# The input's squares in buffers of their own, added on VectorE in one run, and the statistics placed between the middle modulation blocks

## The edit

All 15 squares get room of their own (tile 0 in ACC, tiles 1 to 7 in a new buffer SQI); ScalarE makes the eight of X, then the eight of Y, before it splits s4. VectorE adds all seven other tiles into ACC before it splits s4. The means of ACC are taken in one group ahead of s7, the spread ahead of s11, and the transposition of the scale's rows (`turn_rows`) moves from s11 to s12. ScalarE splits s4 and s5, loads the root's table, splits s6 to s9, takes the root, copies the scale's rows, and then splits s10 to s16. Seven uses of the rotating scratch buffers fall away, so that the later ones shift their places. MS and LAMV move in SBUF.

```diff
-    squares("in")
...
-    MS = at("MS", OAL, 2048)
-    LAMV = at("LAMV", OAH + 16384, 256)
...
+    MS = at("MS", OAH + 16384, 2048)
+    SQI = at("SQI", OAL, 5376)
+    LAMV = at("LAMV", OAL + 21504, 256)
...
+    def sq_in(m):
+
+        return SQI[:, (m - 1) * 768:m * 768] if m else ACC[:, :]
...
             for s, (ch, k) in enumerate((ch, k) for ch in (1, 0) for k in range(8)):
+                if s == 7:
+                    q.wait_ge("consts")
+                    means("f00", ACC, 6, ("acc", "in", 7), True, True, ("acc read", "f00"), into=7)
+                if s == 12:
+                    turn_rows(0, 8, 8)
                 if s == 11:
-                    turn_rows(0, 8, 8)
-                if s == 12:
-                    squares("f00")
-                    last_squares("f00")
-                if s == 14:
                     xs = norm("f00")
...
+        def square_in(m, y):
+
+            if y:
+                q.wait_ge("y", "in", m)
+                e.activation(sq_in(m)[:, 512:768], Y(m), ACT.Square).then_inc(*did("act_done", ("sq", "in", m)))
+            else:
+                q.wait_ge("x", "in", m)
+                e.activation(sq_in(m)[:, 0:512], X(m), ACT.Square).then_inc(*did("act_done", ("sqx", "in", m)))
...
         stream(4)
-        for m in range(8):
-            square("in", m)
-            stream(5 + m)
-            if m == 6:
-                rows(1, 0)
-                rows(1, 1)
+        for y in range(2):
+            for m in range(8):
+                square_in(m, y)
+        stream(6)
         prepare(ACT.Sqrt, "sqrt", "f00")
-        stream(13)
+        stream(10)
         root("f00", 6)
+        rows(1, 0)
+        rows(1, 1)
         stream(17)
...
-            e.tensor_tensor(ACC[:, 0:NT], ACC[:, 0:NT], G(use), ALU.add).then_inc(*did("dve_done", ("acc", "in", m), ("gdone", use)))
+            e.tensor_tensor(ACC[:, 0:NT], ACC[:, 0:NT], sq_in(m), ALU.add).then_inc(*did("dve_done", ("acc", "in", m)))
...
         stream(4)
-        for m in range(1, 7):
-            stream(4 + m)
+        for m in range(1, 8):
             square_sum(m)
-        stream(13)
+        stream(10)
         inverse("f00", 6)
         stream(14)
         first_modulation(0)
```

More of the change, by code:

```diff
@@ L189, in program @@
     FM = at("FM", OHH, 16384)
-    MS = at("MS", OAL, 2048)
-    LAMV = at("LAMV", OAH + 16384, 256)
-    LMS = at("LMS", OAH + 16384 + 1024, 128)
+    MS = at("MS", OAH + 16384, 2048)
+    SQI = at("SQI", OAL, 5376)
+    LAMV = at("LAMV", OAL + 21504, 256)
+    LMS = at("LMS", OAL + 21504 + 1024, 128)
     QKV = [[at(f"QKV{s}{i}", OAH + 16384 + s * 16384 + i * 8192, 2048, R) for i in range(2)] for s in range(2)]
@@ L1053, in square @@
                     q.wait_ge("tile", ("vt", 7))
-                elif up != "in":
+                else:
                     q.wait_ge("acc read", up)
@@ L1676, in square_sum @@
         def square_sum(m):
-            use = ("sq", "in", m)
             q.wait_ge("sq", "in", 0)
@@ L1701, in scaled @@
                 use = ("n", st, k)
-                q.wait_ge("gdone", GBEFORE[use])
+                if GBEFORE[use]:
+                    q.wait_ge("gdone", GBEFORE[use])
                 for s, (src, c, d, kind) in enumerate(spans):
```

## The computation

```
def rms_norm(x, g):
    x32 = x.astype(jnp.float32)
    y = x32 * lax.rsqrt(jnp.mean(x32 * x32, axis=-1, keepdims=True) + EPS)
    return (y * g.astype(jnp.float32)).astype(x.dtype)

def modulate(h, shift, scale):
    return h * (1 + scale) + shift

def ada_params(cond, w_mod, b_mod):
    m = jax.nn.silu(cond) @ w_mod + b_mod
    ...
        mx = ada_params(c, w_mod[i], b_mod[i])
        x = x + 0.5 * mx[2] * swiglu(modulate(rms_norm(x, norm_g[i, 0]), mx[0], mx[1]),
                                     ffn1_w_gu[i], ffn1_w_d[i])
        ...
            y = y + 0.5 * my[2] * swiglu(modulate(rms_norm(y, norm_g[i, 0]), my[0], my[1]),
                                         ffn1_w_gu[i], ffn1_w_d[i])
```

## Where the time went without the edit

| | us |
|---|---|
| median of three runs | 3676.62 (3670.2 to 3682.5) |
| profiled execution, its own time | 3669.41 |
| its span | 3667.6 |
| TensorE matmuls busy | 3510.7 (96%) |
| VectorE busy | 1904.5 (52%) |
| ScalarE busy | 1258.9 (34%) |
| TensorE in the chain that ended last | 85% |

### Profiler output for the unedited kernel

The page is one execution under the profiler, slowest core; times in us unless marked ns, Lnnn a source line. Parts: engine busy times, 40 slices in busy tenths (PEclk is TensorE's granted clock), DMA queues, the critical chain, the costliest instruction groups (busy, mean ns, idle before and its releaser), DMA issues.

```text
span 3667.6 us, 40452 instructions
## 1 busy us (share of the span) xinstructions
PE 3510.7 (96%) x17074; PEld 2882.4 (79%) x17074; DVE 1904.5 (52%) x2633; ACT 1258.9 (34%) x1783; POOL 342.0 (9%) x196
## 2 busy tenths in 40 slices
PE   7999998999889999999999999989999998999998
PEld 5888887788768887888787888766788876678887
DVE  6434344566646454644344333586664548656464
ACT  5313123344433222322233222334442432344242
POOL 1212001111100000000000000420100033010001
PEclk8999999999989999999999999989999999999998
DMA  5323241111016353635213232210232222013321
GB/s 225 121 87 127 97 147 51 35 35 35 29 64 205 126 197 98 203 126 168 95 59 102 92 99 97 84 54 6 74 105 98 92 78 79 6 52 105 97 98 58
DMA packets 95941, 348.83 MB, mean 95 GB/s; under 512 B 10768, under 2 KB 11280, under 8 KB 95248
## 3 DMA queue, kind: packets, MB, share of 16 engines
q1 hardware_dynamic: 94464, 343.07, 28.0%
q10 hardware_dynamic: 1296, 3.18, 0.2%
HBM read 344.11 MB, written 2.10 MB: 94 GB/s over the span
## 4 chain that ended last, share of the span: by engine, by line
PE 85%; DVE 9%; ACT 3%; issue 1%; POOL 1%; DMA 0%; SPq 0%; ACTq 0%; DVEq 0%; POOLq 0%
PE PS L352 84%; DVE CAC L2059 2%; ACT G L1225 1%; DVE ST L1865 1%; PE PS L428 1%; DVE WL L1598 1%; DVE X L2038 1%; DVE PTL L1848 1%; ACT WH L1033 0%; POOL SM L2354 0%; ACT PTH L1206 0%; DVE X L2035 0%; DMA FM<-wst 0%; DVE HL L2043 0%; DVE G L1705 0%
## 5 line engine op out<-in xcount | busy, mean ns | idle before, releaser
L352 PE MATMUL PS<-HH,WH 128*128 128x512 f32 (+1 forms) x3120 | 1192.0, 382 | 32.9 <-DVE HL L1714 14.2
L352 PE MATMUL PS<-HL,WH 128*128 128x512 f32 (+1 forms) x3120 | 1176.0, 377 | 0.0
L352 PE MATMUL PS<-HH,WL 128*128 128x512 f32 (+1 forms) x3120 | 1172.4, 376 | 0.0
L1598 DVE TENSOR_TENSOR WL<-RAW,WH 128x1024 fp32r<-128x1024 f32 x462 | 582.6, 1267 | 754.5 <-ACT WH L1033 754.3
L1033 ACT ACTIVATE WH<-RAW 128x1024 fp32r<-128x1024 f32 x496 | 522.2, 1056 | 1132.8 <-PE PS L352 1119.3
L352 PEld LDWEIGHTS PS<-HH,WH 128*128 128x128 f32 x3120 | 593.7, 190 | 149.5 <-DVE HL L1714 16.5
L352 PEld LDWEIGHTS PS<-HL,WH 128*128 128x128 f32 x3120 | 593.6, 190 | 109.6 <-issue 5.5
L352 PEld LDWEIGHTS PS<-HH,WL 128*128 128x128 f32 x3120 | 592.5, 190 | 108.4
L352 PE MATMUL PS<-AH,WH 128*128 128x512 f32 x1392 | 526.7, 378 | 1.7 <-DVE WL L1598 1.7
L352 PE MATMUL PS<-AL,WH 128*128 128x512 f32 x1392 | 524.1, 377 | 0.0
L352 PE MATMUL PS<-AH,WL 128*128 128x512 f32 x1392 | 522.9, 376 | 0.0
(11 more groups left out here) (284 smaller groups left out, 3276.1 us busy)
## 6 DMA issues: line engine op xcount, KB each, us to landing
RAW<-wst SPq DMA_DIRECT2D x624, 512.0 KB, 3.4
FM<-wst SPq DMA_DIRECT2D x16, 512.0 KB, 14.4
X<-xT SPq DMA_DIRECT2D x1, 2048.0 KB, 10.7
out<-X SPq DMA_DIRECT2D x8, 256.0 KB, 2.0
Y<-yT SPq DMA_DIRECT2D x1, 1024.0 KB, 12.7
PTF<-cb SPq DMA_DIRECT2D x1, 1024.0 KB, 16.3
PTF<-cb ACTq DMA_DIRECT2D x1, 1024.0 KB, 4.8
HM<-sg ACTq DMA_DIRECT2D x4, 256.0 KB, 3.8
```

Source lines behind the costliest of these rows:

```text
L352: return e.matmul(o, l, r, start=start, stop=stop)
L1598: e.tensor_tensor(lo, raw_block(s), f32(hi), ALU.subtract).then_inc(*did("dve_done", ("wlo", b)))
```

## A guess before measuring

Start of the large matmuls bound by VectorE's splits and sums, then TensorE's means; later sums and s10 against unbroken splits and one means group fewer put it at 54 to 57 us (-2 to +1), likeliest 3675.5 us, range 3668 to 3683.

## Measured

The edit hardly moved the run time (-0.18%).

The changed kernel takes 3668.03 us (median of 20 runs, 3664.44 to 3676.03), the kernel before in the same comparison 3676.39 us (median of 20, 3668.83 to 3682.86). The ratio is 0.9982, 95% interval 0.9975 to 0.9989: faster by 0.18%, within the 0.3% band, and the interval leaves out 1.

The account below looks back on a forecast made before the run.

Parts of the forecast that it names:

- the effect is how far the start moves: Start of the large matmuls, 55.90 us before: nothing later changes but scratch buffers' places, so its shift, -2 to +1 us, is everything.
- The forecast of no change beyond 0.3%: Whole kernel: chance 0.92 of within 0.3%, 0.04 of faster and 0.04 of slower by over 0.3%.
- the delay of s4 is given back by the splits without sums: VectorE: s4's split starts 6 us later, given back as s4 to s9 have no sums between; six splits end near 33.6.
- The squares of Y: ScalarE, after the X squares end at 18.8 us: eight of 0.42 us each, ending near 22.2 us.
- the statistics and the spread after the change: Second means group (2.70 us) gone, root earlier; s10 split near 37 us, spread (2.51) and transposition in turn ahead of s12.
- the 8.35 us of the chain ahead of the root: TensorE from 33.27 us in the kernel before: taken as its means, with splits from s13 on waiting behind the root.
- The way to the other side: s4 held back, TensorE idle 12 to 27 us, then at lower clock; twelve blocks slip, costing 5 to 8 us, near 3683.

## Review

### Why the prediction was right in its band and its range, and where it fell short

Here s0 to s15 are the sixteen weight blocks of the first modulation in their order; VectorE and ScalarE split each of them in two parts before TensorE can use it.

**Right: the effect is how far the start moves.** It was said that nothing behind the start of the large matmuls changes but the places of scratch buffers, so that the whole effect is the shift of that start. The next long stretch of TensorE in the chain, near 636 us, begins 581.89 us behind the start before and 581.93 us behind it after, and 581.6 to 582.0 us in all eleven traces of this case: the shift comes through whole as far as that. Over all runs the change is worth 4.6 us of 3675.6, and the traced starts lie 4.1 us apart in the mean. That the scratch buffers' places carry no time is less sure. Turning the ring of these buffers in the kernel before changed its time by a ratio of 1.0002 (0.9991 to 1.0014), but the changed kernel with its ring turned back was 2.0 us slower than unchanged (24 runs against 31), with a standard error of 1.0. The forecast of no change beyond 0.3% held. The time forecast was 3675.5 us with a range of 3668 to 3683; the measured median of 3668.03 us lies 0.03 us inside it, which is luck; the mean of all 31 runs of the changed kernel, 3670.1 us, lies 2.1 us inside.

**Wrong in part: the delay of s4 is given back by the splits without sums.** The forecast had the seven sums from 19.5 to 26.2 us and the split of s4 at 26.2, six us later than before, with the splits to s9 done at 33.6. These times came: the trace shows sums from 19.18 us, the split of s4 at 26.43 us, and the split of s9, 32.46 plus 1.23, done at 33.69. But they give back only 4 of the 6.5 us. Before, the split of s9 was done at 31.22 us, so the changed kernel is still 2.5 us behind there. The rest is won behind it: VectorE had to wait 4.9 us for the root before, and 0.5 us after. The squares of Y were done at 20.9 us and not at 22.2: seven squares of 512 columns took 3.73 us together, 0.53 us each in a row, while a single one takes 0.63, and the forecast had added up single ones. It moved nothing, since the sums start after the second Y square. The Trainium skill, ScalarE: Activation LUTs, What ACT_TABLE_LOAD costs, says that ACTIVATEs issued back to back overlap by about 93 ns; the trace agrees with 0.63 less 0.53.

**Wrong in size: the statistics and the spread after the change.** The forecast had -2 to +1 us for the start and took -1; it moved by -2.35 us between the first two traces and by -4.1 us in the mean of all. The term that was mis-sized is TensorE's stretch around s10 to s13: it was priced with the durations of the kernel before, 2.51 us for the spread, with ScalarE's split of s10 near 37 us, the split of s15 done at 46.5 to 49 us and the large matmuls at 54 to 57. Those durations belong to the low clock. After the change the means took 1.39 us and the spread 1.50, s10 was split on ScalarE from 35.80, s15 was done on VectorE at 46.1, and the large matmuls began at 53.55, 53.17, 53.45 and 52.78 us in four traces. The forecast also called the 8.35 us of the chain ahead of the root TensorE's means; the means are 4.5 us of it, from 37.08 to 41.61 us, and the blocks s10 and s11 with the transposition the rest.

**Wrong: one trace of the kernel before stood for all.** The forecast compared with a start of 55.90 us. Traced again, the same kernel started its large matmuls at 58.88 us, and with only its scratch ring turned at 57.30. The difference lies in one stretch, the 48 matmuls of s10, the transposition, s11 and the two groups of means, that hold the chain ahead of the root: 8.35, 11.82 and 9.84 us. In 33 to 42 us the granted clock was 0.76 of the full 2.4 GHz in the first trace and 0.53 in the second; the transposition took 1.94 us in the one and 3.57 in the other, the first group of means 1.97 and 2.55. When the clock falls to 1.2 GHz differs from run to run of one kernel. The Trainium skill, TensorE: Matmul & The Clock Gate, What's actually happening, says that the count of matmuls at the low clock, as a kernel begins, is run-variable for one and the same kernel; in these two traces the same is seen in a later stretch, with 0.76 and 0.53.

**The way to the other side did not occur.** It was feared that TensorE, idle until 27 us, would run blocks, means and spread at the lower clock, for 5 to 8 us. Of this only the blocks came true, with matmuls of 0.63 us from 27.70 to 31.93 us; means and spread ran at the full clock in every trace of the changed kernel, 1.00 granted in 33 to 42 us.

**The main cause of the measured gain.** The large matmuls start 4.1 us earlier in the mean, because the means, the root and the spread no longer stand in the chain at the low clock. Before, VectorE had split s12 and then stood still until TensorE had done the two groups of means, with the transposition and s11 ahead of them, and ScalarE the root: 4.9 us in the first trace, 8.4 in the second, 6.4 in the one with the turned ring, most of it with TensorE at the low clock. After, the one group of means stands ahead of s7, and the wait for the root is 0.5 and 0.7 us; new waits of 2.5 us (for s10 behind the copy of the rows) and 2.0 us (for the transposition) take a part back. The control: with the squares in their own buffers and the sums in one run as in the change, but means, root, row copies, transposition and spread at their old places, VectorE waits 4.6 us for the root again, the clock is at 0.58 in 42 to 49 us again, and the large matmuls start at 55.92 us. The clock goes with the order in every trace: in 33 to 42 us it was 1.00 in all six traces with means and root at their early places, and 0.76, 0.53 and 0.65 in the kernel before, 0.76 in the control. With sums and splits in turn and the means ahead of s10 it was 0.65, the spread took 2.93 us in front of the transposition, and the start was 54.52 us: the early statistics need the early sums. The earlier place of the spread gives nothing: put back ahead of s14, it let the large matmuls start at 51.93 us.

**How much of it is the clock.** An estimate from the traces puts most of it there. At the full clock, in the changed kernel, the four matmuls of a block take 0.92 us up to the next instruction, a group of means 1.25, the transposition 1.87. With these the 48 matmuls ahead of the root would take some 6.5 us with the gaps between them, where the three traces before have 8.35, 11.82 and 9.84. VectorE would then start s13 at some 40.9 us and end s15 3.8 us later, with the spread done by then, and the large matmuls, 7.5 us behind its first modulated tile, would start near 52.2 us in all three. The changed kernel has its own low clock in s4 to s6; without it the means would start near 31 us and not at 32.45, and the large matmuls near 51.7 us in the mean and not at 53.2. So the low clock cost the kernel before some 5.2 us and the changed one some 1.5, and the order of the work at one and the same clock gives some 0.5 us of the 4.1. No run held the clock at one level, so this split is an estimate and not shown.

**What stays open.** Why the clock stays up in one order and falls in the other was not shown: in the first trace of the kernel before TensorE shows no idle time from 36 to 42 us, and the granted clock went from 0.93 (36 to 38 us) to 0.50 (38 to 42 us). The kernels with the statistics put back and with the start delayed by 2.6 us of additions had means of 3673.0 and 3672.5 us (11 runs each), together 2.8 us below the kernel before with a standard error of 0.8. Their starts of 55.9 us, a single trace each, are 1.5 us ahead of the 57.4 us that the kernel before has in the mean, and the other 1.3 us may be scatter or something that does not hang on the start. The 20 runs that gave 0.9982 may have been lucky for the change: 11 more gave 0.9988 (0.9980 to 0.9997).

### What to carry to other kernels

Statistics made of tiny matmuls that other engines wait for should stand where the chain is on another engine, and be known before they are asked for; what that was worth here was, by the estimate above, mostly a matter of the clock that they met. A duration read in a stretch at the low clock must not be carried to another place in the kernel without asking which clock it will meet there. Where a kernel's runs scatter by 0.4%, one trace of a 20 us stretch is one draw: a second trace of the unchanged kernel, cheap as it is, moved the starting point of the comparison by 3 us, more than the traced gain.

### What the runs showed of the hardware

Behind the start, two traces with the same instructions can differ by more than the change: from the last but one to the last of the chain's stretches of 1602 matmuls, the changed kernel and the same with its ring turned back took 662.3 and 669.9 us. The chain of the changed kernel and then of the one with the turned ring, where the two part:

```profile
2616.54 364.95 PE PS L356 x1602
...
3220.70 48.50 PE PS L356 x226
...
3278.88 364.91 PE PS L356 x1602
```

```profile
2616.08 364.88 PE PS L356 x1602
...
3227.36 48.49 PE PS L356 x226
...
3285.96 364.45 PE PS L356 x1602
```

The windows from 3125 to 3290 us, the changed kernel and then the other: TensorE is busy for 158.55 us in both, at a granted clock of 0.96 and of 0.92.

```profile
3125.00:3290.00 165.00, 158.55 (x801) 112.56 (x801) 103.61 (x209) 68.84 (x130) 12.27 (x9) 0.96 0.10 32
```

```profile
3125.00:3290.00 165.00, 158.55 (x782) 112.65 (x782) 96.73 (x200) 66.86 (x127) 12.26 (x9) 0.92 0.09 29
```

In the 20 runs of the changed kernel the span follows the mean granted clock in the same way: 3662.6 us at 0.970, 3674.1 us at 0.966.
